# Head-wise state write-out, and the sample's phase A driven inside the prompt loop, in a two-layer streaming encoder

### Which function is being tuned?

```python
def mlstm_chunk(carry, xs):
    C, n, m = carry
    q, k, v, ig, lf = xs
    ...
    num = a[..., None] * jnp.einsum('bhvk,bhtk->bhtv', C, q) + jnp.einsum('bhts,bhsv->bhtv', s, v)
    den = a * jnp.einsum('bhk,bhtk->bht', n, q) + jnp.sum(s, axis=-1)
    h = num / jnp.maximum(jnp.abs(den), jnp.exp(-m_t))[..., None]
    ...
    C_new = decay[..., None, None] * C + jnp.einsum('bhsv,bhsk->bhvk', v * wgt[..., None], k)
    n_new = decay[..., None] * n + jnp.einsum('bhs,bhsk->bhk', wgt, k)
    return (C_new, n_new, m_new), h

# prompt: state zero, lax.scan over chunks of 64 -> y_prompt, C_p, n_p, m_p
# sample: (C, n, m), hc = mlstm_chunk((C0, n0, m0), ...) -> y_sample, C_s, n_s, m_s
```

### Which lines change?

`state_out` makes, for each head and each half of v, both 128-column transposes into one bank and one 256-column copy, the first half on ScalarE, the second on VectorE. The staging is 512 columns per head: heads 0 and 1 in `hc`, heads 2 and 3 in `ysb` slot 1. C of a head is stored by one DMA, where there were four. The two stores of n keep their form; they count on the semaphore of the head's staging buffer. In the sample's state load each head has a landing place of its own in `xr`, all four loads of C are issued first, and the copies are split between ScalarE and VectorE. The sample's `genA` is driven in the last turn of the prompt loop, beside `genBl` of the last chunk.

```diff
             def state_out(oC, on, om):
+                stage = [hc[:, :].rearrange("p (h vb k) -> p h vb k", h=2, vb=2), ysb[:, 1, :].rearrange("p (h vb k) -> p h vb k", h=2, vb=2)]
+                bst = [bhch, [bysb[1]]]
                 for hh in range(4):
+                    sg_ = stage[hh // 2]
+                    for vb in range(2):
+                        bank, bb = nextpb()
+                        for c in range(2):
+                            tp(bank[:, c * 128:(c + 1) * 128], Cf[:, hh, c, vb * 128:(vb + 1) * 128], identf[:, :], bCfh + [bidf], [bb], c == 1)
+                        if vb == 0:
+                            acopy(sg_[:, hh % 2, vb, :], bank[:, 0:256], [bb], bst[hh // 2])
+                        else:
+                            vcopy(sg_[:, hh % 2, vb, :], bank[:, 0:256], [bb], bst[hh // 2])
+                    S.dma("sp", oC[hh].rearrange("(vb p) k -> p vb k", p=128), sg_[:, hh % 2, :, :], reads=bst[hh // 2], owner=bst[hh // 2][0])
                     for c in range(2):
-                        for vb in range(2):
-                            bank, bb = nextpb()
-                            tp(bank[:, 0:128], Cf[:, hh, c, vb * 128:(vb + 1) * 128], identf[:, :], bCfh + [bidf], [bb], True)
-                            i = (hh * 4 + c * 2 + vb) % 2
-                            acopy(ctr[:, i, 0:128], bank[:, 0:128], [bb], [bctr[i]])
-                            S.dma("sp", oC[hh, vb * 128:(vb + 1) * 128, c * 128:(c + 1) * 128], ctr[:, i, 0:128], reads=[bctr[i]])
-                        S.dma("sp", on[hh:hh + 1, c * 128:(c + 1) * 128].rearrange("a k -> k a"), Cf[:, hh, c, 256:257], reads=bCfh, owner=bctr[0])
-                S.dma("sp", om, mprev[:, :], reads=[bmprev], owner=bctr[1])
+                        S.dma("sp", on[hh:hh + 1, c * 128:(c + 1) * 128].rearrange("a k -> k a"), Cf[:, hh, c, 256:257], reads=bCfh, owner=bst[hh // 2][0])
+                S.dma("sp", om, mprev[:, :], reads=[bmprev], owner=bysb[1])
...
             for g in range(NCH + 1):
                 A_after = mkA(g + 2)
+                if g == NCH:
+                    A_next = genA(NS, x1s_t[:, :], bx1s, 33, 0, 0)
                 drive([mkBl(g - 1), mkBe(g), A_next, A_after],
...
             state_out(o_C_p, o_n_p, o_m_p)
             for hh in range(4):
-                S.dma("sp", ctr[:, :, :], sC[hh].rearrange("(vb p) k -> p vb k", p=128), writes=bctr, owner=bctr[0])
+                c0 = xr[:, hh, 0:512].rearrange("p (vb k) -> p vb k", vb=2)
+                S.dma("sp", c0, sC[hh].rearrange("(vb p) k -> p vb k", p=128), writes=[bxr[hh]], owner=bxr[hh])
+            for hh in range(4):
+                c0 = xr[:, hh, 0:512].rearrange("p (vb k) -> p vb k", vb=2)
                 for c in range(2):
                     bank, bb = nextpb()
                     for vb in range(2):
-                        tp(bank[:, vb * 128:(vb + 1) * 128], ctr[:, vb, c * 128:(c + 1) * 128], identf[:, :], bctr + [bidf], [bb], vb == 1)
-                    acopy(Cf[:, hh, c, 0:256], bank[:, 0:256], [bb], [bCfh[hh]])
-                    S.dma("sp", Cf[:, hh, c, 256:257], sn[hh:hh + 1, c * 128:(c + 1) * 128].rearrange("a k -> k a"), writes=[bCfh[hh]], owner=bctr[1])
-            S.dma("sp", mprev[:, :], sm, writes=[bmprev], owner=bctr[1])
-            drive([genA(NS, x1s_t[:, :], bx1s, 33, 0, 0)])
+                        tp(bank[:, vb * 128:(vb + 1) * 128], c0[:, vb, c * 128:(c + 1) * 128], identf[:, :], [bxr[hh], bidf], [bb], vb == 1)
+                    if c == 0:
+                        acopy(Cf[:, hh, c, 0:256], bank[:, 0:256], [bb], [bCfh[hh]])
+                    else:
+                        vcopy(Cf[:, hh, c, 0:256], bank[:, 0:256], [bb], [bCfh[hh]])
+                    S.dma("sp", Cf[:, hh, c, 256:257], sn[hh:hh + 1, c * 128:(c + 1) * 128].rearrange("a k -> k a"), writes=[bCfh[hh]], owner=bysb[1])
+            S.dma("sp", mprev[:, :], sm, writes=[bmprev], owner=bysb[1])
             drive([genBe(NS, 0, 0)])
             drive([genBl(NS, x1s_t[:, :], bx1s, 0, 0, ys)])
             state_out(o_C_s, o_n_s, o_m_s)
```

### What did one profiled run look like?

The page is one execution under the profiler, slowest core; times in us unless marked ns, Lnnn a source line. Parts: engine busy times, 40 slices in busy tenths (PEclk is TensorE's granted clock), DMA queues, the critical chain, the costliest instruction groups (busy, mean ns, idle before and its releaser), DMA issues.

```text
span 3226.3 us, 40188 instructions; the slowest of 8 cores (3204.9 to 3226.3 us)
## 1 busy us (share of the span) xinstructions
PE 1980.3 (61%) x12159; PEld 1085.0 (34%) x12302; DVE 1261.0 (39%) x2773; ACT 1278.8 (40%) x2548; POOL 444.6 (14%) x344
## 2 busy tenths in 40 slices
PE   0666768576776764127777677677777777775040
PEld 0233333333333332014444444443443444442020
DVE  2243333334333333223544544544544544554020
ACT  3333342433334232224544554554554455453020
POOL 0001101020110101001211211221221121121000
PEclk9967768586766766557888888788788788777565
DMA  9111202020110102460000000000000000000100
GB/s 262 53 40 40 79 1 79 1 79 27 53 62 18 49 31 84 136 217 1 27 27 14 27 27 14 27 27 14 27 27 14 27 27 24 17 21 14 20 13 15
DMA packets 50468, 141.91 MB, mean 44 GB/s; under 512 B 10149, under 2 KB 15525, under 8 KB 50258
## 3 DMA queue, kind: packets, MB, share of 16 engines
q1 hardware_dynamic: 50258, 139.34, 13.2%
HBM read 101.24 MB, written 38.08 MB: 43 GB/s over the span
## 4 chain that ended last, share of the span: by engine, by line
PE 21%; ACT 11%; issue 10%; DVE 8%; DMA 7%; DVEq 1%; SPq 0%; ACTq 0%; POOL 0%; POOLq 0%
PE pbb L227 15%; ACT L241 4%; PE pST L227 3%; PE pT L230 2%; DMA stg<-w1in 2%; DMA n_p<-Cf 2%; DVE Cf L247 2%; DMA n_s<-Cf 2%; DVE hc L253 1%; ACT sg L241 1%; ACT kT L233 1%; ACT hc L241 1%; ACT junk L241 1%; ACT big L241 1%; PE pPV L227 1%
## 5 line engine op out<-in xcount | busy, mean ns | idle before, releaser
L227 PE MATMUL pbb<-W,hT 128*128 128x512 bf16 (+2 forms) x2811 | 709.6, 402 | 86.9 <-ACT sg L241 60.3
L227 PEld LDWEIGHTS pbb<-W,hT 128*128 128x128 bf16 (+1 forms) x2920 | 286.2, 107 | 444.4 <-issue 224.9
L241 ACT ACT_TABLE_LOAD x179 | 229.7, 1283 | 179.7 <-PE pbb L227 111.4
L227 PE MATMUL pbb<-hT,W 128*128 128x512 bf16 x1007 | 237.9, 397 | 29.8 <-DVE ysb L244 24.5
L230 PE MATMUL pT<-identb,h 128*128 128x128 bf16 (+1 forms) x528 | 65.2, 302 | 310.6 <-DVE h L251 178.8
L247 POOL TENSOR_TENSOR ysb<-ysb,stg 128x1024 f32<-128x1024 f32 x32 | 75.1, 2347 | 986.9 <-DVE sm L798 946.1
L244 DVE COPY ysb<-pbb 128x512 f32<-128x512 f32 x132 | 91.2, 691 | 280.8 <-ACT junk L241 248.5
L247 DVE TENSOR_TENSOR PT<-expo,E 128x640 bf16<-128x640 bf16 (+4 forms) x208 | 93.2, 449 | 223.2 <-ACT expo L241 164.8
L241 ACT ACTIVATE expo<-pST 128x640 bf16<-128x640 f32 (+4 forms) x208 | 129.2, 638 | 117.7 <-PE pST L227 112.8
L247 POOL TENSOR_TENSOR ysb<-ysb,xq 128x1024 f32<-128x1024 f32 x32 | 76.3, 2384 | 705.3 <-DVE ysb L256 585.9
L227 PE MATMUL pST<-hT,W 128*128 128x128 bf16 (+1 forms) x2112 | 171.2, 257 | 0.0
(11 more groups left out here) (159 smaller groups left out, 3051.1 us busy)
## 6 DMA issues: line engine op xcount, KB each, us to landing
stg<-w1in SPq DMA_DIRECT2D x40, 512.0 KB, 5.5
stg<-xp SPq DMA_DIRECT2D x32, 512.0 KB, 6.8
xq<-xp SPq DMA_DIRECT2D x32, 512.0 KB, 4.2
x1d<-ysb SPq DMA_DIRECT2D x32, 512.0 KB, 2.9
stg<-x1d SPq DMA_DIRECT2D x32, 512.0 KB, 4.0
yp<-ysb SPq DMA_DIRECT2D x32, 512.0 KB, 3.4
stg<-w0in SPq DMA_DIRECT2D x24, 512.0 KB, 6.1
stg<-w0out SPq DMA_DIRECT2D x8, 512.0 KB, 6.4
```

The lines of the kernel that those rows point to most:

```text
L227: S.op("pe", lambda e: e.matmul(out=out, lhsT=lhsT, rhs=rhs, start=start, stop=stop), reads, writes, inc)
L241: S.op("act", lambda e: e.activation(out=out, in_=in_, func=func, scale=scale, **kw), reads, writes)
```

### How fast was the old version?

| what | value |
|---|---|
| time, median of 3 (lowest to highest) | 3230.0 us (3221.11 to 3281.86) |
| profiled execution, own time | 3227.84 us |
| its span, slowest core (all cores) | 3226.3 us (3204.9 to 3226.3) |
| busy of the span: PE, PEld, DVE, ACT, POOL | 61%, 34%, 39%, 40%, 14% |
| chain that ended last: n_p<-Cf, n_s<-Cf | 2%, 2% |
| DMA | 141.91 MB, 50468 packets, 10149 of them under 512 B |

### Faster or slower?

Faster: a run takes 2.9% less time than it did.

The changed kernel took 3136.5 us (median of 10 runs), the kernel before 3229.74 us (10 runs on the same chip); the ratio is 0.9709, with a 95% interval of 0.969 to 0.9727. It is faster by 2.9%.

What follows compares the result with a forecast made beforehand. It took column stores of n to bound the write-outs in the last 274 us, where TensorE mostly idles. Gains of 43, 38, 13 and 12 us sum to 106, hence 3124 us; it said 3132, between 3105 and 3178.

Steps and rivals of the forecast that it cites:

- The small stores bind the write-outs: Both state write-outs, 76 and 71.5 us: eight n stores in a row, each landing about 7 us after issue, hold up copies.
- its 7 us are a latency that stores can share: Write-outs: n stores in flight together overlap their 7 us; if they serialise at memory, each write-out saves only some 18 us.
- A write-out of 33 us, three rounds of 11: Each write-out: three rounds of about 8.5 us landing plus 2.5 us copies and issues, some 33 us; 43 and 38 us less.
- A state load of 14 to 16 us in place of 28, 13 us less: Sample's state load: C loads hide under the last n stores; per head one n load between two copies, about 3.5 us.
- Phase A: 12 of 24 us hidden: Sample's phase A joins the last chunk's late phase, TensorE busy 14.56 of 36 us there; 12 of its 24 us taken.
- the margin of 8: Whole time: 3132 us said in place of the summed 3124, since stores in flight together will slow each other somewhat.

### Why was the prediction right?

The main cause of the gain: the stores of n as 128 elements of 4 bytes, which land 7 to 8 us after issue, stood one behind another eight times per state write-out; the change left three rounds, each of two or four such stores in flight together. With these stores taken out of the kernel before, each write-out fell from about 72 us to 18.9 and the kernel took 0.9653 of its time (0.9622 to 0.9684), more than the whole change brought (0.9709).

- **The small stores bind the write-outs, and a semaphore that they share with the staging buffer puts them in a row.** Right, with a refinement. Giving them a semaphore of their own in the kernel before brought only 1.05%: the staging copies then waited for C stores issued behind an n store, whose median landing rose from 2.6 to 6.5 us. What counts is the number of store rounds in a row. Issuing the two n stores of a head together, with nothing else changed, gave about 1.2% (two runs, 3188 and 3191 us against a median of 3229), 16 and 22 us per write-out. The rest of the way, 21 and 14 us (the wait behind the prompt's write-out counted in), came with the batching: one C store and two copies per head, and staging in two buffers, so that heads 1 and 2 share a round. These parts of the batching were not run apart.
- **No packet moves in the tail of such a store, so its 7 us are a latency that stores can share.** Right for two in flight, which in the kernel before had a median landing of 7.0 us against 7.5 for one at a time. In the changed kernel, with a C store of 256 KB ahead of them and two or four in flight, the medians of the eight cores were 6.6 to 10.3 us and the slowest store took 14.9 (11.4 before); whether the C store or the number in flight slows them was not run apart. The Trainium skill, "DMA: Bandwidth & Descriptors", section "Anatomy of one DMA", puts most of the fixed cost of a DMA, about 2 us in its measurement of DMAs issued from GpSimd, on the receipt of the last write. The trace agrees on the place (nothing moves in the last 5 us of a store of n), not on the size, which is 7 to 8 us here.
- **A write-out of 33 us, three rounds of 11,** was too short. From the first C store to the first n load the prompt's takes 28.1 + 11.2 = 39.3 us (76.1 before), the last one 36.8 (72.2). The term that was mis-sized is the round: 11 us predicted, 12 to 13 measured. A round ends with the slowest of its stores, and on the slowest core those in the chain took 7.8 to 14.9 us. So the write-outs gave 36.8 and 35.4 us, not 43 and 38.
- **A state load of 14 to 16 us in place of 28, 13 us less,** was the worst term. From the first n load to the load of m it fell from 26.0 to 19.7 us. I counted four n loads between copies, one for each head; there are eight. The prompt's last n stores count on the semaphore on which the sample's n loads count, and whoever waits for a DMA waits for all issued on its semaphore, so each head's first copy waited for the n load of the head before. With the n stores on another semaphore the load took 14.0 us, the length forecast.
- **Phase A: 12 of 24 us hidden.** Near: the sample's phases fell by 22.1 us, and the last late phase, up to the write-out, grew by 12.3, which leaves 9.8. With phase A put back the kernel took 0.9736 of the time before against 0.9709, about 9 us, though the intervals overlap.

Put right, the sum is 36.8 + 35.4 + 6.3 + 9.8 = 88 us on the median core, where the prediction added up 106 us of gains and took 8 off for stores that slow each other. The time, which is that of the slowest core, fell by 93 us, and 3136.5 us is within 5 us of the 3132 forecast, for the forecast reasons. That it came so close is partly luck. The write-outs gave 9 us less than forecast, because their rounds were longer, and that is what the margin of 8 was for. The load gave 7 us less and phase A 2, for which nothing had been taken off; against that, the time fell by 5 us more than this sum for the median core (in the profiles the span of the slowest core fell by 94 us, of the median core by 90).

**What is left.** With the n stores left out of the changed kernel its write-outs take 9.6 and 13.0 us in place of 28.1 and 36.8, and the kernel 0.9487 of the time before. The Trainium skill, "DMA: Bandwidth & Descriptors", section "Rules for kernel authors", says that a last dimension that is not contiguous becomes one descriptor per element, and to rearrange it. The trace agrees: in the kernel before, 176 packets of less than 512 B moved between the issue of one n store of 128 elements and its landing. A store of n as contiguous rows was not tried.

### What carries over to other kernels?

Where the engines idle and the chain names one small DMA again and again, count how many of its landings stand in a row, and cut their number, rather than their bytes or the compute between them. Look at everything that counts on one semaphore: a DMA that shares it becomes part of every wait on it, and moving a slow store elsewhere helps only if the stores behind it don't inherit its landing. An independent phase that is moved beside one whose engines are partly idle is worth what is left after the delay that it causes; here that was less than half of its length.

### What did the runs show of the hardware that was not expected?

Stores and loads issued behind a column store (n, 128 elements of 4 bytes) landed late here, a very small one too. The 16-byte store of m, issued 0.8 us behind an n store, took 6.87 us to land in the kernel before, and 1.15 us where no n stores are made; the first of the four C loads behind the last n stores took 10.18 us in the changed kernel and 3.11 us without n stores.

```profile
3056.99 6.87 DMA m_p<-mprev
```

```profile
3013.08 3.11 DMA stg<-sC
```

The first line is of the chain of the kernel before, the second of that of the changed kernel without n stores. The Trainium skill, "DMA: Bandwidth & Descriptors", section "Queues, rings and completion order", states that the semaphore increment of a DMA lands only after every earlier write from the same DMA engine. The 6.87 us against 1.15 agree with that, and so do the C stores of the kernel before, whose median landing rose from 2.6 to 6.5 us when the n stores got a semaphore of their own and C stores were issued behind pending ones. It does not explain all: in the changed kernel with n stores on their own semaphore, the first C store of the prompt's write-out is issued 0.4 us ahead of the n stores, yet the next head's C store, whose copies wait for the first one alone, followed 12 us or more later on five of the eight cores, and 3 to 5 us later on three. Why a column store takes 7 us to land, with no packet moving in the last 5, stays open.
